# Modulation sums of a decoder trunk: from TensorE column sums to VectorE row sums over a transposed matrix

**Profiler page.** The page is one execution under the profiler, slowest core; times in us unless marked ns, Lnnn a source line. Parts: engine busy times, 40 slices in busy tenths (PEclk is TensorE's granted clock), DMA queues, the critical chain, the costliest instruction groups (busy, mean ns, idle before and its releaser), DMA issues.

```text
span 1478.0 us, 28648 instructions
## 1 busy us (share of the span) xinstructions
PE 1363.7 (92%) x11945; PEld 1262.1 (85%) x11945; DVE 1003.5 (68%) x1321; ACT 642.7 (43%) x941; POOL 212.0 (14%) x250
## 2 busy tenths in 40 slices
PE   1799998998899998999989999999988999899997
PEld 1799987978689888999879998798867898799986
DVE  5777767657655776776677676775765478766756
ACT  2434335475623335334353343447563343643333
POOL 2032201011020001232003221000102000022200
PEclk9999999999999999999999999999999999999999
DMA  8999976927203857898669996863550095699852
GB/s 291 307 279 270 300 236 194 256 58 194 64 3 101 272 179 209 250 271 269 231 202 273 274 294 245 274 176 96 149 144 10 3 305 180 180 285 261 282 201 100
DMA packets 354073, 301.81 MB, mean 204 GB/s; under 512 B 19871, under 2 KB 295344, under 8 KB 353968
## 3 DMA queue, kind: packets, MB, share of 16 engines
q1 hardware_dynamic: 353968, 300.36, 67.8%
HBM read 299.28 MB, written 1.05 MB: 203 GB/s over the span
## 4 chain that ended last, share of the span: by engine, by line
PE 78%; DVE 12%; ACT 5%; DVEq 2%; issue 1%; DMA 1%; ACTq 0%; SPq 0%
PE PS L1526 17%; PE PS L1474 16%; PE PS L1476 15%; PE PS L1475 15%; DVE wl L933 3%; DVE ada_acc L1021 3%; PE PS L1908 2%; ACT wh L607 2%; PE PS L1556 2%; DVE x L980 1%; DMA raw<-in_mix_w_in 1%; PE PS L1727 1%; PE PS L1563 1%; PE PS L1899 1%; PE PS L1516 1%
## 5 line engine op out<-in xcount | busy, mean ns | idle before, releaser
L933 DVE TENSOR_TENSOR wl<-raw,wh 128x1024 fp32r<-128x1024 f32 (+1 forms) x400 | 468.6, 1212 | 251.7 <-ACT wh L607 251.7
L607 ACT ACTIVATE wh<-raw 128x1024 fp32r<-128x1024 f32 (+1 forms) x400 | 396.7, 1038 | 550.0 <-PE PS L1476 382.1
L1474 PE MATMUL PS<-h_hi,wh 128*128 128x256 f32 x2128 | 606.3, 285 | 18.1 <-DVE h_lo L955 14.1
L1475 PE MATMUL PS<-h_lo,wh 128*128 128x256 f32 x2128 | 598.2, 281 | 0.0
L1476 PE MATMUL PS<-h_hi,wl 128*128 128x256 f32 x2128 | 597.9, 281 | 0.0
L1474 PEld LDWEIGHTS PS<-h_hi,wh 128*128 128x128 f32 x2128 | 406.5, 191 | 23.2 <-issue 20.7
L1475 PEld LDWEIGHTS PS<-h_lo,wh 128*128 128x128 f32 x2128 | 407.9, 192 | 0.6 <-issue 0.5
L1476 PEld LDWEIGHTS PS<-h_hi,wl 128*128 128x128 f32 x2128 | 406.1, 191 | 0.0
L1021 DVE SCALAR_TENSOR_TENSOR ada_acc<-ada_w_ring,cact,ada_acc 128x512 f32<-128x512 f32 x280 | 218.3, 780 | 23.4 <-issue 0.4
L1387 POOL CAST hid_hi<-hf 128x256 fp32r<-128x256 f32 x88 | 64.0, 728 | 434.7 <-DVE hf L992 434.7
L1526 PE MATMUL PS<-wh,hid_hi 128*128 128x512 f32 x320 | 101.4, 398 | 0.0
(11 more groups left out here) (305 smaller groups left out, 1510.6 us busy)
## 6 DMA issues: line engine op xcount, KB each, us to landing
raw<-in_ffn_w_in SPq DMA_DIRECT2D x176, 512.0 KB, 5.4
ada_w_ring<-in_ada_w SPq DMA_DIRECT2D x160, 512.0 KB, 5.1
raw<-in_mix_w_in SPq DMA_DIRECT2D x90, 512.0 KB, 6.2
raw<-in_ffn_w_out SPq DMA_DIRECT2D x44, 1024.0 KB, 5.6
raw<-in_branch_w SPq DMA_DIRECT2D x8, 1024.0 KB, 8.4
raw<-in_mix_w_out SPq DMA_DIRECT2D x8, 1024.0 KB, 4.8
gate_row<-in_ada_b SPq DMA_DIRECT2D x6, 512.0 KB, 6.7
raw<-in_mix_w_in SPq DMA_DIRECT2D x2, 1024.0 KB, 6.3
```

The lines of the kernel that those rows point to most:

```text
L607: nc.scalar.activation(wh[:, s % 2, h * n:(h + 1) * n], raw[:, s % 4, h * n:(h + 1) * n], ACT.Copy).then_inc(*one("w_hi"))
L933: V.tensor_tensor(wl[:, s % 2, h * n:(h + 1) * n], raw[:, s % 4, h * n:(h + 1) * n], wh[:, s % 2, h * n:(h + 1) * n].bitcast(F32), ALU.sub ...
L1474: M(out, wh[(slice(None),) + wsl], rhs_h, start=start, stop=False, skip_group_check=True)
L1475: M(out, wh[(slice(None),) + wsl], rhs_l, start=False, stop=False, skip_group_check=True)
```

**Timings so far.**

| what | value |
|---|---|
| measured time, median of 3 | 1481.54 us |
| the profiled execution's own time | 1479.83 us |
| its span in the profile | 1478.0 us |
| TensorE matmul busy | 1363.7 us, 92% |
| TensorE weight load busy | 1262.1 us, 85% |
| VectorE busy | 1003.5 us, 68% |
| ScalarE busy | 642.7 us, 43% |
| GpSimd busy | 212.0 us, 14% |
| HBM read | 299.28 MB, 203 GB/s over the span |
| chain that ended last | PE 78%, DVE 12%, ACT 5% |

**Computes.**

```python
c_act = jax.nn.silu(c)                                             # (1, 1024)
for l in range(DEPTH):                                             # DEPTH = 2
    mod = (c_act @ ada_w[l] + ada_b[l]).reshape(bsz, 3, 3, D_MODEL)  # ada_w[l]: 1024 x 9216
    h = _modulated_norm(x, norm_g[l, 0], mod[:, 0, 0], mod[:, 0, 1])  # shift, scale
    x = x + MACARON_WEIGHT * mod[:, 0, 2][:, None, :] * _swiglu(h, ffn1_w_in[l], ffn1_w_out[l])
    h = _modulated_norm(x, norm_g[l, 1], mod[:, 1, 0], mod[:, 1, 1])
    x = x + mod[:, 1, 2][:, None, :] * _token_mixer(h, ...)
    h = _modulated_norm(x, norm_g[l, 2], mod[:, 2, 0], mod[:, 2, 1])
    x = x + MACARON_WEIGHT * mod[:, 2, 2][:, None, :] * _swiglu(h, ffn2_w_in[l], ffn2_w_out[l])
return _rms_norm(x, final_norm_g)
```

**Patch.** The host hands the modulation matrix over transposed, so that an output column lies on one partition along its 1024 inputs. c is spread over all partitions (`crow`, 128 x 1024), and silu is taken of it there. One VectorE instruction per piece multiplies the piece by crow and sums along the row into one column of `adac`. `ada_sum` is gone; `gate_sum` becomes four transposes of a broadcast column. The piece's size and the ring stay. At the start the order of the loads is new (c and the identity first, x ahead of the other constants, the first weight slot before the last four pieces), and x's norm and the first slot's rounding are put among the first sixteen pieces.

```diff
@@ SyncE
-            wada = a["ada_w"].rearrange("l (k p) n -> p (l k) n", p=P)
+            wada = a["ada_w"].rearrange("l (g p) k -> p (l g) k", p=P)
...
-                sp.dma_start(ada_w[:, n % 4, :].rearrange("p (k n) -> p k n", k=2),
-                             wada[:, bass.ds(layer * KD + (n % 4) * 2, 2), bass.ds(o(512) + group * 512, 512)])\
+                sp.dma_start(ada_w[:, n % 4, :], wada[:, layer * N_ADA * KD + group * 4 + n % 4, :])\
                     .then_inc(sem(f"ada_loaded{n % 4}"), 16)
...
-            sp.dma_start(cst[:, :], a["consts"]).then_inc(sem("cst_loaded"), 16)
-            sp.wait_ge(sem("zeroed"), 1)
-            sp.dma_start(vrows[0:KD, 0, :], a["c"].rearrange("b (k p) -> (b k) p", p=P))\
-                .then_inc(sem("c_loaded"), 16)
-            sp.dma_start(posi[NOPE:P, :], a["positions"].broadcast_to([P - NOPE, T]))\
-                .then_inc(sem("pos_loaded"), 16)
+            sp.dma_start(crow[:, :], a["c"].broadcast_to([P, D])).then_inc(sem("c_loaded"), 16)
+            sp.dma_start(cst[:, 0:P], a["consts"][:, 0:P]).then_inc(sem("id_loaded"), 16)
             for n in range(4):
                 ada(n, still, 0)
             sp.dma_start(x[:, :, :], a["x"][0].rearrange("(t p) d -> p t d", p=P)).then_inc(sem("x_loaded"), 16)
+            sp.dma_start(posi[NOPE:P, :], a["positions"].broadcast_to([P - NOPE, T]))\
+                .then_inc(sem("pos_loaded"), 16)
+            sp.dma_start(cst[:, P:N_CST], a["consts"][:, P:N_CST]).then_inc(sem("cst_loaded"), 16)
+            sp.wait_ge(sem("zeroed"), 1)
             for n in range(4, 16):
                 if n == 8:
-
-                    sp.wait_ge(sem("cT_ready"), 1)
                     row_loads(0, 0)
                     row_loads(0, 1)
+                if n == 12:
+                    in_loads(0, 0, 0)
                 ada(n, still, 0)
@@ ScalarE
-            nc.scalar.activation(cact[:, 0:KD], bank(6)[:, 0:KD], ACT.Silu).then_inc(sem("cact_ready"), 1)
+            nc.scalar.activation(crow[:, :], crow[:, :], ACT.Silu).then_inc(sem("c_ready"), 1)
             norm_stats(0, 0, inc=once)
+            round_w(0, still, 0)
+            vectors(0)
@@ VectorE
             def ada(n, o, l, inc=one):
 
-                q = n % 4
-                dve.drain()
-                dve.wait_ge(sem(f"ada_loaded{q}"), l * (18 * 16) + 16 * (n // 4 + 1) + o(16))
-                if q == 0 and n:
-
-                    dve.wait_ge(*at("acc_used", n // 4 + o(1), l))
-                    if n // 4 - 1 in (9, 10, 14, 20):
-                        gate_row(n // 4 - 1, l)
-                for k in range(2):
-                    w = ada_w[:, q, k * 512:(k + 1) * 512]
-                    cc = cact[:, 2 * q + k:2 * q + k + 1]
-                    if q == 0 and k == 0:
-                        V.tensor_scalar(acc[:, :], w, cc, None, ALU.mult)
-                    else:
-                        if k:
-                            dve.drain()
-                        last = V.scalar_tensor_tensor(acc[:, :], w, cc, acc[:, :], ALU.mult, ALU.add)
-                last.then_inc(*inc("ada_used"))
+                q, gr = n % 4, n // 4
+                if q == 0 and gr - 1 in (9, 10, 14, 20):
+                    gate_row(gr - 1, l)
+                dve.wait_ge(sem(f"ada_loaded{q}"), l * (18 * 16) + 16 * (gr + 1))
+                col = ADA_COL.get(gr, 4 * (gr % 16)) + q
+                V.scalar_tensor_tensor(ada_w[:, q, :], ada_w[:, q, :], 1.0, crow[:, :], ALU.mult, ALU.mult,
+                                       accum_out=adac[:, col:col + 1]).then_inc(*inc("ada_used"))
...
             for n in range(16):
+                if n == 10:
+                    norm_root(0, 0, once)
+                if n == 13:
+                    norm_row(0, 0)
+                if n == 14:
+                    split(0, still, 0)
                 ada(n, still, 0, inc=once)
...
-                if l == 0:
-                    split(0, still, l)
-                norm_root(l, 0, one if l else once)
+                if l:
+                    norm_root(l, 0)
+                    norm_row(l, 0)
+                else:
+                    dve.drain()
                 norm(l, 0)
@@ TensorE
-            def ada_sum(gr, l, o=still, inc=one):
-
-                col = ADA_COL.get(gr, 4 * (gr % 16))
-                pe.wait_ge(*at("ada_used", 4 * gr + 4 + o(4), l))
+            def gate_sum(gr, l):
+
+                pe.wait_ge(*at("ada_used", 4 * gr + 4, l))
                 for i in range(4):
-                    ins = M(PS[:, 7, bass.ds(o(4) + col + i, 1)], acc[:, i * P:(i + 1) * P], onecol,
-                            start=True, stop=True)
-                ins.then_inc(*inc("acc_used"))
-
-            def gate_sum(gr, l, o=still):
-
-                pe.wait_ge(*at("ada_used", 4 * gr + 4 + o(4), l))
-                M(bank(GATE_ROW_BANK[gr]), ones, acc[:, :], start=True, stop=True).then_inc(*one("acc_used"))
+                    col = ADA_COL[gr] + i
+                    ins = nc.tensor.transpose(PS[:, GATE_ROW_BANK[gr], i * P:(i + 1) * P],
+                                              adac[:, col:col + 1].broadcast_to([P, P]), ident)
+                ins.then_inc(*one("gate_cols"))
...
-                    if f == 0 and j % 4 == 0 and j >= 4:
-                        ada_sum(3 + j // 4, l, o)
-                    if f == 1 and j % 4 == 0 and j >= 8:
-                        ada_sum(14 + j // 4, l, o)
...
+            pe.wait_ge(sem("id_loaded"), 16)
+            turn_x(0, 0)
+            spread_rms(0, 0, once)
+            vectors(0)
             pe.wait_ge(sem("cst_loaded"), 16)
-            pe.wait_ge(sem("c_loaded"), 16)
-            pe.wait_ge(sem("zeroed"), 1)
-            nc.tensor.transpose(PS[:, 6, 0:P], vrows[:, 0, :], ident).then_inc(sem("cT_ready"), 1)
-            pe.wait_ge(sem("cact_ready"), 1)
-            for gr in range(4):
-                ada_sum(gr, 0, inc=once)
 
             for l in range(DEPTH):
-                if l == 0:
-                    vectors(l)
-                    norm(0, 0, inc=once)
                 ffn(l, 0)
```

More of the change, by code:

```diff
@@ L93 @@
 N_VEC = 132
-(C_ID, C_ONE, C_BLK, C_TRI, C_SBM, C_MIN, C_CAUS, C_RST0, C_RST1, C_ROPE) = range(10)
+(C_ID, C_ONE, C_BLK, C_TRI, C_MIN, C_CAUS, C_RST0, C_RST1, C_ROPE) = range(9)
 (K_ID, K_LO1, K_UP, K_UPI, K_UP1, K_UP2, K_UP4, K_UP8, K_UP16, K_UP32) = range(10)
 LEVELS = (K_UP2, K_UP4, K_UP8, K_UP16, K_UP32)
-N_CST = 10 * P + 10 * CHUNK
+N_CST = 9 * P + 10 * CHUNK
 def shape_constants():
@@ L105, in shape_constants @@
     same = (r // CHUNK) == (c // CHUNK)
-    out = [np.eye(P), np.ones((P, P)), same, r >= c, r < c, np.where(r < c, 0.0, NEG), np.where(c <= r, 0.0, NEG)]
+    out = [np.eye(P), np.ones((P, P)), same, r >= c, np.where(r < c, 0.0, NEG), np.where(c <= r, 0.0, NEG)]
     reset = np.ones((P, T))
@@ L140 @@
     "shift_d": 12, "kk0": 1, "X_ready": 10, "vec_rows": 1, "w_used": 100,
-    "acc_used": 18, "out_done": 9, "sb_scored": 3, "sb_summed": 3, "sb_y": 3,
+    "gate_cols": 6, "out_done": 9, "sb_scored": 3, "sb_summed": 3, "sb_y": 3,
     "mla_sum": 1, "mla_rb": 1, "mla_k": 3, "mla_v": 2, "mla_q": 3, "mla_scored": 2, "mla_tr": 6,
@@ L159 @@
 ADA_ORDER = {4: 6, 5: 7, 6: 8, 7: 9, 8: 12, 9: 4, 10: 5, 11: 13, 12: 14, 13: 15, 14: 10, 15: 11, 20: 16, 21: 17}
-ADA_COL = {4: 16, 5: 20, 6: 24, 7: 28, 8: 32, 11: 36, 12: 40, 13: 44}
+ADA_COL = {4: 16, 5: 20, 6: 24, 7: 28, 8: 32, 11: 36, 12: 40, 13: 44, 9: 48, 10: 52, 14: 56, 15: 60, 20: 64, 21: 68}
+GATE_POS = (9, 10, 14, 15, 20, 21)
 Z_BANKS, S_BANK, Y_BANK = (4, 7), 4, 7
@@ L188, in hybrid_trunk @@
         ada_w = sb("ada_w_ring", [P, 4, SLOT // 2])
-        acc = sb("ada_acc", [P, 512])
+        crow = sb("c_row", [P, D])
+        adac = sb("ada_cols", [P, 72])
         x = sb("x", [P, TT, D])
@@ L203, in hybrid_trunk @@
         omka = sb("omka", [P, 3])
-        cact = sb("cact", [P, KD])
         mla_stat = sb("mla_stat", [P, 2, 12])
@@ L221, in chunk_mask @@
         def chunk_mask(n):
-            c0 = 10 * P + n * CHUNK
+            c0 = 9 * P + n * CHUNK
             return cst[:, c0:c0 + CHUNK].unsqueeze(1).unsqueeze(1).broadcast_to([P, 2, 3, CHUNK])
@@ L438, in ada, with in_loads @@
                 layer, group = ada_place(n, l)
-                sp.dma_start(ada_w[:, n % 4, :].rearrange("p (k n) -> p k n", k=2),
-                             wada[:, bass.ds(layer * KD + (n % 4) * 2, 2), bass.ds(o(512) + group * 512, 512)])\
+                sp.dma_start(ada_w[:, n % 4, :], wada[:, layer * N_ADA * KD + group * 4 + n % 4, :])\
                     .then_inc(sem(f"ada_loaded{n % 4}"), 16)
+            def in_loads(l, f, j):
+                s = (FFN1_IN, FFN2_IN)[f] + j
+                free(s, still, l)
+                for half in (1, 0):
+                    c0 = half * F + j * P
+                    sp.dma_start(halves(s)[:, half], win[f][:, l * KD:(l + 1) * KD, c0:c0 + P])\
+                        .then_inc(sem(f"raw_loaded{s % 4}"), 16)
```

(101 more changed lines are left out.)

**Predicted.** Loads were to bound the start and TensorE the FFNs: 1481.5 - 7 (start) - 25 (column sums) - 2 (gate sums) + 1 (loads) = 1448.5 us. Predicted 1449 us, range 1439 to 1463.

**After the run.** Faster: a run takes 2.8% less time than it did.

The changed kernel takes 1444.74 us, the median of four runs (1431.94 to 1447.43), against 1481.26 us of the kernel before in the same session. The ratio on record is 0.9721, with a 95% interval of 0.969 to 0.9751 (the two medians alone give 0.9753). The forecast was 1449 us, 1439 to 1463.

The account below looks back on a forecast made before the run.

Parts of the forecast that it names:

- Column sums, forecast at 25 us: After the start: 24 sums cost TensorE about 1.3 us each, 31 us in all; four fifths, 25 us, gained.
- Gate sums (the twelve whose result is a row), forecast at 2 us: After the start: the twelve gate sums become slightly cheaper, 2 us gained in all.
- Start, forecast at 7 us: Before the first FFN matmul: loads set the pace, last sum near 41.5 us, first matmul near 44 us, about 7 us gained.
- the norm under the loads: At the start: x's norm, the constants' transposes and the first split go under the loads; part of about 7 us gained.
- Loads, 1 us taken back: First FFN: TensorE asks about 5% more, 294 GB/s, close under the 309 seen; 1 us deducted from the gain.
- VectorE, forecast to add nothing: On the pieces: a single pass of about 1.4 us against two of 0.75 and their drains, adding nothing.
- The forecast's way to a slower kernel: FFNs: load-held, VectorE pass well over 2 us, splits late, 0.3 us over about 140 pieces, about 1485 us; slower 0.02.

**Why the prediction was right, and where its steps were off.**

The time fell from 1481.3 to 1444.7 us (forecast 1449 us, range 1439 to 1463). **The main cause is that the 24 column sums (four small matmuls each) no longer interrupt TensorE's stream of matmuls.** With only these sums, and VectorE's waits for them, taken out of the old kernel it took 1449.6 us against 1484.8 us on the same chip. With idle sums put back into the changed kernel (they multiply a constant operand, and nobody reads or waits for the result) it took 1469.1 us, where the changed kernel took 1444.7 us and, timed again on another chip, 1438.7 us. Giving VectorE its old amount of work back left it at 1445.8 us.

The forecast gain of 32.5 us is nearer to the first comparison (36.5 us) than to the second (45.3 us, from 1484.0 to 1438.7 us), whose time lies just below the range. The mechanism was the one forecast, but not every step was:

- **Column sums, forecast at 25 us** (24 sums at 1.3 us, four fifths of it on the path). The price, read from a single sum, was right: 18 sums in the FFNs had gaps of 1.25 us each, 22.6 us in all, and 1.6 us more in the longer step right behind each. The forecast took a fifth of the sums' 31 us off for the mixers, where TensorE waits for others anyway; in fact the FFNs gave all and the six sums in the mixers (7.8 us at the forecast's price) nothing in the end. Waits that were there anyway are only part of what took them, so that 25 and 24.2 us agree this well is partly luck. In layer 0's mixer the time regained over the two sums of the input part (from 16.7 to 19.5 us ahead of the old kernel) was gone a little later, in a stretch where TensorE was granted a lower clock. The same piece of latent attention (a branch of the mixer), before at 355.62 us and after at 336.13 us; the columns are the window, its length, busy time and count of PE, PEld, DVE, ACT and POOL, the granted clock, the DMA share and GB/s:

```profile
355.62:372.99 17.37, 12.62 (x94) 10.58 (x93) 9.43 (x16) 11.19 (x26) 2.20 (x2) 1.00 0.87 248
```

```profile
336.13:356.25 20.12, 15.37 (x92) 12.38 (x92) 9.33 (x16) 11.19 (x26) 2.42 (x2) 0.83 0.73 214
```

  The granted clock is 1.00 before and a mean of 0.83 after, so part of the stretch ran at 1.2 GHz, and 2.75 us were lost. It isn't this run alone: the mixers of the two profiled kernels with sums take 313.9 us on average, those of six profiles without them 313.8 us (310.6 to 316.1). Over its two mixers TensorE was granted the low clock for 20.5 and 23.9 us in the two profiles with sums, and for 27.3 to 37.5 us in the six without, 31.8 us on average. At half the clock the 9.6 us more cost at most 4.8 us, an estimate from these numbers. The later gate sums also wait longer for VectorE's pieces (5.7 us in two waits, before 2.8 us). Together that is about what six sums cost, but why the mixers without sums are granted the low clock for longer wasn't tried. Four of the 24 sums, in layer 1's second FFN, had no use at all: there both kernels make the shift and scale of layer 0's first norm over again, and nothing reads them.
- **Missed altogether: the pitch.** TensorE's matmuls go on at 113.3 or at 117.8 ns from start to start, and a break can switch it. The old kernel changed pitch at its sums and lost 8.3 us to the long one over the input parts of its four FFNs; six profiles without sums lost 0.2 to 9.6 us, 3.3 us on average; the one with idle sums 14.2 us. Unbroken, an FFN's input part keeps the pitch it began with. So a sum costs its gap and a chance of the long pitch behind it. The profiled run of the changed kernel happened to lose 9.6 us, 1.3 us more than the old one (and 1.1 us more in the output parts), and so shows less than the change is worth on average.
- **Gate sums (the twelve whose result is a row), forecast at 2 us:** undersized. The eight in the FFNs cost the stream 8.2 us before and 3.8 us after, 4.4 us less. The forecast gave no working for its 2 us; the gap from start to start is what they cost.
- **Start, forecast at 7 us:** 5.6 us in the profile. But the first matmul comes at 45.2, 42.6 and 43.5 us in three profiles of the new start and at 50.9 and 51.9 us in two of the old one, 7.6 us earlier on average, so the size was right. The way to it was not: the forecast had the loads set the pace up to the last sum, near 41.5 us. In the profile the last row sum ended at 42.5 us because the split of the first weight slot (2.4 us on VectorE) stood ahead of the last two pieces; with the norm and the split behind the pieces the row sums ended at 37.4 us, and the first matmul still came at 45.9 us. So that the norm under the loads brings much of the gain is not borne out. Most of it comes with the new path of the pieces and the new order of the loads, which weren't tried apart; of the old path, VectorE's wait for TensorE took 2.0 us in each group of four pieces.
- **Clock, not in the forecast.** In the old kernel the first FFN's matmuls followed each other every 0.213 us from 50.9 to 56.8 us, at a granted clock of 0.50:

```profile
51.00:56.00 5.00, 5.00 (x24) 5.00 (x25) 5.00 (x13) 3.27 (x6) 0.00 (x0) 0.50 1.15 317
```

  In the changed one they had the same 0.213 us from 45.2 to 48.3 us. The profile shows a clock of 1.00 there, but its record of the granted clock begins only at 48.2 us, so the low clock is read from the step. In all FFNs such stretches cost 8.0 us before and 5.3 us after.
- **Loads, 1 us taken back:** not needed. The first FFN drew 307 GB/s with TensorE busy 90.00 of 90 us.
- **VectorE, forecast to add nothing:** right. A piece takes 1.22 us plus 0.08 us for reading the sum (estimated at 1.4), and 70 us of added work moved the kernel by 1 to 7 us. The forecast's way to a slower kernel needed FFNs held by the loads and a pass of well over 2 us; neither came. (Its price, 0.3 us over 140 pieces on top of the forecast, would be 1490 us and not 1485.)

The FFNs' account: column sums 24.2, gate sums 4.4, low clock 2.7, pitch -2.4, together 28.9 us; measured 28.8 us. With the start's 5.6 us and the mixers' 0.0 us that is the span's 34.5 us, but for rounding. The total came out near the forecast because the long pitch (2.4 us) and the start's profile (1.4 us short) took most of what the low clock (2.7 us) and the gate sums (2.4 us beyond the forecast) gave; that these nearly cancel is luck.

**What to carry to other kernels.**

Where TensorE's stream is unbroken, price a small job put into it by the gap from start to start of the matmuls around it, not by its busy time: four matmuls of one column cost 1.25 us of a stream with a pitch of 0.11 us. Sums over partitions can be taken off TensorE when the matrix can be laid out so that another engine sums along its rows and has the time: here VectorE, whose 70 us of added work moved the kernel by 1 to 7 us. When single profiles of two versions differ by less than some 10 us in this kernel, compare the pitch of the stretches first and repeat both on one chip: a gain of 9 us by one reordering (the first norm behind the pieces, 1435.9 us against 1444.7) vanished so: repeated, the two took 1439.3 and 1438.7 us.

**What the runs showed of the hardware.**

- Two pitches of the same matmul stream (weights 128x128, 256 columns) at a granted clock of 1.00: 113.3 and 117.8 ns. Within an unbroken FFN input part (1056 matmuls) the pitch never changed, in six profiles; four of their 24 FFNs had the long one. With sums in the stream every change of pitch inside an FFN lay at a sum, though not every sum changed it. What chooses the pitch is open. The DMA rate doesn't go with it: 303 and 308 GB/s went with the short one, 315 GB/s with the long one and 273 GB/s with the short one.
- In the mixers TensorE was granted the low clock for 20.5 and 23.9 us in the two profiles with column sums, and for 27.3 to 37.5 us in the six without. What the cause is, is open.
- A sum of four one-column matmuls opens 0.82 us in the stream when its operand is ready, 1.12 us behind a stretch of long pitch and 1.33 us behind one of short pitch when the operand comes from VectorE; behind the short pitch TensorE stands waiting for VectorE, 0.26 us in most cases, behind the long one 0.04 to 0.06 us.
- GpSimd's rounding of an FFN tile (hid_hi) took 728 ns before and 1103 ns after, and the subtraction after it 915 and 739 ns, the same in every profile with the one-pass row sum alone; with the added VectorE pass they were 427 and 1415 ns. GpSimd's work is the same in all of them and only VectorE's differs beside it, so the durations go with what VectorE does. It is off the path here.
